# First stage of a decoder block on 8 cores: order of projection units, and which engine scales and evicts which block

## The diff under test

`first_units` puts K and Q of the own blocks ahead of V, and `first_schedule` begins at block 8 with up to eight quanta a block. Blocks with t % 4 == 3 are scaled by GpSimd in two passes: `xt` by the reciprocal root, in place, then by `gbc` into `xs`. ScalarE evicts blocks with t % 4 == 0, VectorE the other three of four. There are four buffers `xs` instead of two and nine `xt` instead of ten. The first weights are requested once the first x tile has landed; `gbc` is requested ahead of `ident`, and `sgc` and `lamv` later. The `ones` matmuls and the work on `c3` move behind attention, and the two small sums for lambda into the first stage.

```diff
@@ -22,7 +22,8 @@
 LAM_INIT = 0.8 - 0.6 * 1.0
 NEG = -30000.0
 VW = 130
-NX = 10
+NX = 9
+NXS = 4
 NP = 4
 NWB = 4
 
@@ -117,17 +118,20 @@
 
 def first_units():
 
-    return [u for i in range(4) for u in (i, 8 + i, 12 + i)] + [u for i in range(4, 8) for u in (i, 12 + i)]
+    return [0, 1, 2, 8, 9, 10, 3, 11] + [12, 13, 14, 15] + [u for i in range(4, 8) for u in (i, 12 + i)]
 
 
 def first_schedule():
 
 
-    done, out = 0, []
+    units, done, out = first_units(), 0, []
     for t in range(NB):
         groups = max(0, (t - 2) // 4)
-        ready = 24 * min(groups, 4) + 16 * max(0, groups - 4)
-        done = min(done + 6, ready)
+        ready = 0
+        while ready < NPROJ and (units[ready] % 4 + 4 * (4 <= units[ready] < 8 or units[ready] >= 16)) < groups:
+            ready += 1
+        if t >= 8:
+            done = min(done + 8, 8 * ready)
         out.append(done)
     return out
 
@@ -135,7 +139,8 @@
 def psum_uses():
 
     order, filled = [0, 1, 2, 3, 7, 4, 5, 6], [0] * 8
-    units = [("vb", hf, s) for hf in range(2) for s in range(NOWN)]
+    units = [("rw", hf) for hf in range(2)]
+    units += [("vb", hf, s) for hf in range(2) for s in range(NOWN)]
     units += [("za",) + x for x in tiles()]
     for n, x in enumerate(tiles()):
         units.append(("u",) + x)
...
@@ -232,7 +238,7 @@
                 if b_ == 0:
                     with es1a:
                         xt = [sbuf(es1a, "xt%d" % i, [128, D], F32) for i in range(NX)]
-                        xs = [sbuf(es1a, "xs%d" % i, [128, D], BF16) for i in range(2)]
+                        xs = [sbuf(es1a, "xs%d" % i, [128, D], BF16) for i in range(NXS)]
                         st0 = sbuf(es1a, "st0", [128, 4 * NB], F32)
                         gbc = sbuf(es1a, "gbc", [128, D], F32)
             P = [sbuf(es1, "P%d" % i, [128, 2, 512], BF16) for i in range(NP)]
...
@@ -302,8 +310,6 @@
         s_full = [semaphore("s_full%d" % i) for i in range(8)]
         s_empty = [semaphore("s_empty%d" % i) for i in range(8)]
         s_wsb = semaphore("s_wsb")
-        s_rw = semaphore("s_rw")
-        s_c3 = semaphore("s_c3")
         s_vbs = semaphore("s_vbs")
         s_on = semaphore("s_on")
         s_vn = semaphore("s_vn")
@@ -381,25 +387,32 @@
 
         def ht_done(eng, t):
 
-            if t % 2 == 0:
-                eng.wait_ge(s_hta, t // 2 + 1)
+            if t % 4 == 0:
+                eng.wait_ge(s_hta, t // 4 + 1)
             else:
-                eng.wait_ge(s_htd, t // 2 + 1)
+                eng.wait_ge(s_htd, t - t // 4)
+
+        def scaled(eng, t):
+
+            if t % 4 == 3:
+                eng.wait_ge(s_xp, t // 4 + 1)
+            else:
+                eng.wait_ge(s_xs, t + 1 - (t + 1) // 4)
 
 
         def sp_program():
             e = nc.sync
             for t in range(NB):
                 if t == 1:
+                    e.dma_start(out=gbc[:], in_=ng_d[:].partition_broadcast(128)).then_inc(s_gbc, 16)
                     e.dma_start(out=ident[:], in_=ident_d[:, :]).then_inc(s_const, 16)
-                    e.dma_start(out=sgc[:], in_=sgc_d[:, :]).then_inc(s_const, 16)
-                    e.dma_start(out=gbc[:], in_=ng_d[:].partition_broadcast(128)).then_inc(s_gbc, 16)
+                if t == NX:
+                    e.dma_start(out=sgc[:], in_=sgc_d[:, :]).then_inc(s_sgc, 16)
                     e.dma_start(out=lamv[:], in_=lam_d[:].partition_broadcast(128)).then_inc(s_lamv, 16)
-                if t == NX:
                     e.dma_start(out=trim[:], in_=tri_d[:, :]).then_inc(s_mask_c, 16)
                     e.dma_start(out=bias[:], in_=bias_d[:, :]).then_inc(s_bias, 16)
                 if t >= NX:
-                    e.wait_ge(s_xs, t - NX + 1)
+                    scaled(e, t - NX)
                 e.dma_start(out=xt[t % NX][:], in_=x_d[t * 128:(t + 1) * 128, :]).then_inc(s_x[t % NX], 16)
 
             e.dma_start(out=wst[:], in_=wst_d.rearrange("g s t -> s g t")).then_inc(s_c2, 16)
@@ -447,10 +460,21 @@
                                 "(dc p) c -> p dc c", p=128)).then_inc(s_wh[n % NWB], 16)
 
             v_ones(0)
+
+            e.wait_ge(s_x[0], 16)
             pair_weights(0)
-
-            e.wait_ge(s_hta, NOWN)
-            e.wait_ge(s_htd, NOWN)
+            e.wait_ge(s_gbc, 16)
+            for t in range(3, NB, 4):
+                e.wait_ge(s_rc, t + 1)
+                if t >= NXS:
+                    e.wait_ge(s_tp, t - NXS + 1)
+                e.tensor_tensor(out=xt[t % NX][:], in0=xt[t % NX][:],
+                                in1=st0[:, 4 * t + 3:4 * t + 4].to_broadcast([128, D]), op=ALU.mult).then_inc(s_xq, 1)
+                e.wait_ge(s_xq, t // 4 + 1)
+                e.tensor_tensor(out=xs[t % NXS][:], in0=xt[t % NX][:], in1=gbc[:], op=ALU.mult).then_inc(s_xp, 1)
+
+            e.wait_ge(s_hta, NB // 4)
+            e.wait_ge(s_htd, NB - NB // 4)
             v_ones(1)
             pair_weights(1)
             e.wait_ge(s_mask_c, 16)
@@ -481,11 +505,11 @@
             e = nc.tensor
 
             def transposes(t):
-                e.wait_ge(s_xs, t + 1)
+                scaled(e, t)
                 if t >= 4:
                     ht_done(e, t - 4)
                 for dc in range(8):
-                    mm = e.transpose(tbank(t % 4)[:, dc, :], xs[t % 2][:, dc * 128:(dc + 1) * 128], ident[:])
+                    mm = e.transpose(tbank(t % 4)[:, dc, :], xs[t % NXS][:, dc * 128:(dc + 1) * 128], ident[:])
                 mm.then_inc(s_tp, 1)
 
             def quantum(p, k):
@@ -560,7 +584,6 @@
                 p, (G, j, which, c0, c1, i_d) = STEPS[n]
                 if n == 0:
                     e.wait_ge(s_vones, 2)
-                    e.wait_ge(s_c3, 1)
                 elif n == FIRST[p]:
                     e.wait_ge(s_vones, 4)
                     e.wait_ge(s_pev, evicted(p, 19))
@@ -576,7 +599,7 @@
                 if PVS[n + 1] > PVS[n]:
                     mm.then_inc(s_pv, 1)
 
-            e.wait_ge(s_const, 32)
+            e.wait_ge(s_const, 16)
             sched = first_schedule()
             for t in range(NB):
                 transposes(t)
@@ -584,13 +607,6 @@
                     quantum(0, k)
             for k in range(sched[-1], NQUANTA):
                 quantum(0, k)
-
-            e.wait_ge(s_wsb, 1)
-            e.wait_ge(s_pev, NPROJ // 2)
-            e.wait_ge(s_pea, NPROJ // 2)
-            for hf in range(2):
-                mm = e.matmul(bank(4 + hf), lhsT=ones[:], rhs=wsb[:, 4 * hf:4 * hf + 4, :], start=True, stop=True)
-            mm.then_inc(s_rw, 1)
             qk(0)
             for n in range(NSTEPS):
                 p = STEPS[n][0]
@@ -624,6 +640,12 @@
 
             e.wait_ge(s_exp, NSTEPS)
             e.wait_ge(s_pev, evicted(NH - 1, NPROJ - 1))
+
+            e.wait_ge(s_wsb, 1)
+            for hf in range(2):
+                b = ready(("rw", hf))
+                e.matmul(bank(b), lhsT=ones[:], rhs=wsb[:, 4 * hf:4 * hf + 4, :], start=True, stop=True
+                         ).then_inc(s_full[b], 1)
             for hf in range(2):
                 e.wait_ge(s_wh[hf], 32)
                 for s in range(NOWN):
@@ -726,7 +748,7 @@
                     square(i)
                 if 0 <= i - 1 < NB:
                     root(i - 1)
-                if 0 <= i - 3 < NB and (i - 3) % 2 == 0:
+                if 0 <= i - 3 < NB and (i - 3) % 4 == 0:
                     evict(i - 3)
 
                 units = sched[i - 4] // 8 if i >= 4 else 0
@@ -835,10 +857,12 @@
                 c4 = 4 * t
                 e.wait_ge(s_rt, t + 1)
                 e.reciprocal(out=st0[:, c4 + 3:c4 + 4], in_=st0[:, c4 + 2:c4 + 3]).then_inc(s_rc, 1)
+                if t % 4 == 3:
+                    return
                 e.wait_ge(s_rc, t + 1)
-                if t >= 2:
-                    e.wait_ge(s_tp, t - 1)
-                e.scalar_tensor_tensor(out=xs[t % 2][:], in0=xt[t % NX][:], scalar=st0[:, c4 + 3:c4 + 4], in1=gbc[:],
+                if t >= NXS:
+                    e.wait_ge(s_tp, t - NXS + 1)
+                e.scalar_tensor_tensor(out=xs[t % NXS][:], in0=xt[t % NX][:], scalar=st0[:, c4 + 3:c4 + 4], in1=gbc[:],
                                        op0=ALU.mult, op1=ALU.mult).then_inc(s_xs, 1)
 
             def evict(t):
@@ -904,8 +928,15 @@
                     mean_square(i - 1)
                 if 0 <= i - 2 < NB:
                     normalize(i - 2)
-                if 0 <= i - 3 < NB and (i - 3) % 2 == 1:
+                if 0 <= i - 3 < NB and (i - 3) % 4:
                     evict(i - 3)
+                if i == 24:
+                    e.wait_ge(s_lamv, 16)
+                    e.scalar_tensor_tensor(out=junkp[:, 0:64], in0=lamv[:, 0:64], scalar=1.0, in1=lamv[:, 64:128], op0=ALU.mult,
+                                           op1=ALU.mult, accum_out=lamw[:, 0:1]).then_inc(s_lamp, 1)
+                    e.wait_ge(s_lamp, 1)
```

(32 more changed lines are left out.)

## What the kernel has to compute

```python
h = rms_norm(x, norm_g[l])                       # x: (4, 4096, 1024) float32
proj = jnp.einsum('bsd,dc->bsc', h, w_in[l])     # w_in: 1024 x 9216
q, k, v, z_a, u, vb, z_b, g_a, g_b = jnp.split(proj, split_idx, axis=-1)
o = diff_attention(qh, kh, vh, lam, slopes)      # 8 heads, two softmax maps each, causal, ALiBi
y_a = rms_norm(o, subln_g[l]) * (1.0 - lam_init) * silu(z_a)
y_b = gelu(u) * (w_causal @ layer_norm(gelu(vb), ln_g, ln_b) + b_s) * silu(z_b)
merged = sigmoid(g_a) * (y_a @ w_a) + sigmoid(g_b) * (y_b @ w_b)
return rms_norm(x + merged @ w_out, final_g)
```

## The kernel as it stood

| what | value |
|---|---|
| time, median of 3 runs | 1342.26 us (1339.61 to 1343.51) |
| the profiled execution | 1340.3 us, its span 1339.1 us |
| spans of the 8 cores | 1332.6 to 1339.1 us |
| TensorE busy (matmul) | 1233.5 us, 92% |
| ScalarE, VectorE, GpSimd busy | 712.5, 565.4, 132.3 us |
| share of TensorE in the chain that ended last | 81% |

### One profiled run, no edit

One profiled execution on the slowest core, in us unless ns is written; L12 is line 12 of the kernel. 1 busy time (PEld: TensorE's weight loads), 2 busy tenths in 40 slices (PEclk: granted clock), 3 DMA queues, 4 the chain that ended last, 5 costly groups with the idle time before them and its releaser, 6 DMA issues.

```text
span 1339.1 us, 27350 instructions; the slowest of 8 cores (1332.6 to 1339.1 us)
## 1 busy us (share of the span) xinstructions
PE 1233.5 (92%) x9886; PEld 682.9 (51%) x9886; DVE 565.4 (42%) x1041; ACT 712.5 (53%) x1131; POOL 132.3 (10%) x184
## 2 busy tenths in 40 slices
PE   1687999999999999999898979999999999999997
PEld 1454566566566456456464644444555444444443
DVE  3583223323422422533435467840347521233367
ACT  4585777777777777667565564433333211111143
POOL 1001001002001101101011151000000001101000
PEclk9798999999999999999999967999999999999999
DMA  9854000002100000400000072224235204175024
GB/s 214 248 150 49 1 2 2 1 2 27 23 1 2 1 1 2 49 1 2 1 2 1 2 92 36 32 32 57 38 81 110 48 1 63 50 140 63 1 80 173
DMA packets 64193, 63.05 MB, mean 47 GB/s; under 512 B 2880, under 2 KB 53440, under 8 KB 64064
## 3 DMA queue, kind: packets, MB, share of 16 engines
q0 software_dynamic: 49920, 25.17, 15.6%
q1 hardware_dynamic: 14144, 36.12, 8.5%
HBM read 78.06 MB, written 8.39 MB: 65 GB/s over the span
## 4 chain that ended last, share of the span: by engine, by line
PE 81%; ACT 6%; issue 4%; DVE 4%; DMA 4%; POOL 1%; ACTq 0%; DVEq 0%; POOLq 0%
PE psall L621 29%; PE psall L555 13%; PE psall L516 12%; PE psall L522 9%; PE psall L539 9%; ACT sb_P L753 5%; PE psall L632 4%; PE psall L683 4%; DMA sb_wV<-w_in 4%; POOL sb_P L472 1%; DVE sb_KT L858 1%; PE psall L648 1%; PE psall L658 1%; PE psall L488 0%; ACT sb_junk L695 0%
## 5 line engine op out<-in xcount | busy, mean ns | idle before, releaser
L753 ACT ACTIVATE sb_P<-psall,sb_bias 128x256 bf16<-128x256 f32 (+3 forms) x696 | 498.9, 749 | 209.8 <-PE psall L539 206.1
L555 PE MATMUL psall<-sb_V,sb_P 128*128 128x130 bf16 x3192 | 278.8, 223 | 40.5 <-ACT sb_P L753 21.9
L621 PE MATMUL psall<-sb_hT_own,sb_wh 128*128 128x512 bf16 x1280 | 294.5, 379 | 0.0
L555 PEld LDWEIGHTS psall<-sb_V,sb_P 128*128 128x128 bf16 x3192 | 207.9, 98 | 125.2 <-issue 84.0
L621 PEld LDWEIGHTS psall<-sb_hT_own,sb_wh 128*128 128x128 bf16 x1280 | 123.3, 98 | 139.9
L539 PE MATMUL psall<-sb_QT,sb_KT 64*128 64x512 bf16 (+3 forms) x1060 | 181.9, 341 | 0.0
L780 ACT ACTIVATE sb_tA<-psall 128x512 bf16<-128x512 f32 x96 | 57.3, 597 | 219.4 <-PE psall L621 219.3
L472 POOL TENSOR_TENSOR sb_P<-sb_P,sb_trim 128x256 bf16<-128x256 bf16 x128 | 89.0, 696 | 608.5 <-ACT sb_P L753 608.4
L861 DVE CAST sb_V<-psall 128x512 bf16<-128x512 f32 x58 | 40.1, 692 | 161.9 <-PE psall L522 161.9
L539 PEld LDWEIGHTS psall<-sb_QT,sb_KT 64*128 64x128 bf16 x1060 | 50.8, 93 | 88.7 <-issue 47.5
L858 DVE CAST sb_KT<-psall 128x512 bf16<-128x512 f32 x62 | 42.8, 690 | 110.0 <-PE psall L516 110.0
(11 more groups left out here) (119 smaller groups left out, 1009.1 us busy)
## 6 DMA issues: line engine op xcount, KB each, us to landing
sb_xt<-x SPq DMA_DIRECT2D x32, 512.0 KB, 15.8
sb_wh<-w_in POOLq DMA_DIRECT2D x24, 512.0 KB, 11.5
sb_o_n<-x SPq DMA_DIRECT2D x8, 512.0 KB, 10.3
sb_YA<-x SPq DMA_DIRECT2D x8, 512.0 KB, 11.0
out<-sb_o_n SPq DMA_DIRECT2D x16, 256.0 KB, 2.1
out<-sb_YA SPq DMA_DIRECT2D x16, 256.0 KB, 2.2
sb_wK<-w_in POOLq DMA_DIRECT2D x4, 512.0 KB, 11.1
sb_wQ<-w_in POOLq DMA_DIRECT2D x4, 512.0 KB, 13.2
```

The source lines that it names most:

```text
L555: mm = e.matmul(reg, lhsT=P[n % NP][:, m, i * 128:(i + 1) * 128], rhs=V[p % 2][:, NOWN * which + j, :], start=first, stop=False, skip_grou ...
L621: mm = e.matmul(bank(b), lhsT=wt[:, dc, c4 * 128:(c4 + 1) * 128], rhs=srcT[:, dc, tg * 512:(tg + 1) * 512], start=(dc == 0), stop=(dc == 7))
L753: ex = e.activation(out=P[n % NP][:, :, a:b], in_=S[:, :, a:b], func=AF.Exp, scale=0.125, bias=bias[:, col:col + 1])
```

## Measured

The kernel now needs 0.87% more time.

The ratio of the changed kernel to the kernel before is 1.0087, with a 95% interval of [1.0072, 1.0102]: about 11.7 us slower. The changed kernel took 1352.14, 1352.59 and 1355.21 us, against a median of 1341.57 us for the kernel before in 6 runs.

A forecast was written before the change was run, and what follows sets the result against it. VectorE was taken to bound the first stage from 60 us. Stage end 5.7 us later, less 4.3 given back, plus 1.0 for moved matmuls, gave about +2.4 us, with at most 1 us contention: 1345 us, range 1334 to 1354.

The forecast's parts named there:

- The sum: Whole kernel: 5.7 us later stage end, less 4.3 given back, plus 1.0 for moved matmuls, about +2.4 us.
- The wait for V's weights goes: First stage: TensorE's 11.6 us wait for wV disappears, as the new order needs V only at block 18.
- Two passes of GpSimd take about 5.0 us: First stage, every fourth block: each GpSimd pass over 1,024 elements about 2.5 us, both about 5.0.
- A round of four blocks takes about 11.5 us, seven rounds 80: First stage: passes, transposing, evicting, scalings and small terms make about 11.5 us against 8.8; seven rounds end at 100 us.
- GpSimd begins its first block at 20 us, and the stage ends 11.3 us after it begins its last: First stage: first GpSimd block ready at about 20 us; after seven rounds, GpSimd, transposes and three last units add 11.3.
- The stage ends 5.7 us later: End of first stage: TensorE finishes at 111.3 us instead of 105.6, 5.7 us later.
- The c3 work behind attention gives back 4.3 us and costs 1.0: Start of attention: exponentials start about 4.3 us sooner relative to the stage's end; moved matmuls cost 1 us behind attention.
- Contention between GpSimd and VectorE is no more than 1 us: First stage: GpSimd and VectorE working at once add no more than 1 us.
- If the two passes took 3.5 us, the kernel would end at about 1333 us: First-stage rival: passes 3.5 us, not 5, shorten rounds by 1.5 us; kernel about 1333 us; chance of over 0.3% faster 0.25.

## Review

### Why the prediction was right, and what it under-sized

The change was forecast to make the kernel slower, 1345 us in a range of 1334 to 1354. It took about 1352.6 us, a ratio of 1.0087 [1.0072, 1.0102] to 1341.6 us before: right in direction and in the mechanism, about 8 us short in size. The sum came to 2.4 us more than before; 11.7 us were measured, and the time lies inside the range by 1.4 us only.

**The main cause: VectorE and TensorE stand in order behind the block that GpSimd scales.** The prediction said that VectorE, working in program order, would stand at the eviction of every fourth block until GpSimd's two passes over it and its transposes are done. With VectorE scaling all blocks again and the rest of the change kept, the kernel took 1332.5 us, 0.9931 of the kernel before: the scaling of 8 blocks on GpSimd costs 21 us, give or take 4. Two runs split that. With GpSimd's work kept and only the evictions placed two blocks later, so that VectorE has more to do before it must wait, 15 of the 21 us came back (0.9972); that move also shifted ScalarE's and the projection evictions, whose share was not measured. With GpSimd's passes made but waited for by nobody, only about 7 of the 21 remained (0.9981 against 0.9931), about the 6 that the later evictions had left. And with one pass instead of two, 23 us came back (0.9912): the loss hangs on the length of GpSimd's work, 5.2 us for both passes, against the 2.3 us of work that VectorE has between the reciprocal and the eviction of the same block. The trace shows the stand itself, 3.6 us of VectorE and 3.3 us of TensorE in a round.

**Step by step.**

- *The wait for V's weights goes.* Right. TensorE's 11.6 us of idle time before the first V unit is gone. But it was in part traded for another: in the run with VectorE scaling all, ScalarE on core 3 waited 8.2 us for an x tile and TensorE 8.3 us for the block made of it, where before V's weights had held TensorE for 9.6 us on that core. Set beside the kernel before with only the c3 work moved (0.9931 and 0.9965), that run puts order, weights and the other parts of the first stage together at about 4.6 us, give or take 4. How much less it would be without the new wait was not measured.
- *Two passes of GpSimd take about 5.0 us.* The number is right: 1.89 and, beside a scaling of VectorE, 3.13 us, with the gap between them 5.17. In part that is luck: with no scaling beside them the two took 4.4 us (1.89 and 2.34, with the gap), and the rest is time in which GpSimd waits its turn, which the prediction had priced elsewhere. The estimate scaled a small multiply of 256 elements (0.667 us) to 1,024. The Trainium skill's GPSIMD Engine Reference, section 3.1, gives 4497 ns for a float32 addition of 2,048 elements, from which an estimate of 2.25 us for 1,024 follows; the trace has 2.34 us where VectorE is not scaling, 4% more, so it agrees.
- *A round of four blocks takes about 11.5 us, seven rounds 80.* This is the term that was mis-sized. Measured on core 3: 88.9 us, 12.7 a round. Most of the 8.9 us too many lie in three rounds. One of 14.5 us waited for an x tile, which ScalarE got only at 32.95 us after 6.0 us of standing. In those of 14.2 and 13.4 us TensorE was slow behind its wait, which the sum left out: after it had stood for 3.3 us, its transposes took 1.01 us instead of 0.61 and its next unit 3.07 instead of 1.89, while the granted clock was at the lower of its two levels (0.51 from 72.0 to 75.4 us, 0.50 from 85.6 to 89.0; 1.2 and not 2.4 GHz), and VectorE then stood again for TensorE's later transposes, 1.1 and 0.8 us. The round of 14.2 us also holds the two small sums for lambda that the change put there, 0.5 us. The clock alone does not explain it: the round of 11.9 us has such a stretch too.
- *GpSimd begins its first block at 20 us, and the stage ends 11.3 us after it begins its last.* 17.4 and 10.7 us: 3.2 us in favour of the change.
- *The stage ends 5.7 us later.* It ends 17.4 us later. Besides the rounds, the base was wrong: I took 105.6 us from the slowest core's trace, while four cores averaged 102.0 before, 3.6 us less.
- *The c3 work behind attention gives back 4.3 us and costs 1.0.* Right, as far as the noise lets it be seen: forecast was 3.3 us net, and alone on the kernel before it gained 4.7 us net (0.9965 [0.9951, 0.9980], 2.7 to 6.6 us).
- *Contention between GpSimd and VectorE is no more than 1 us.* Wrong. With passes that nobody waits for it cost about 7 us. The traces show its form: a pass of GpSimd and a scaling of VectorE take turns. Of the scalings that began during a pass, nearly all ended 1.07 to 1.10 us behind its end, and the second passes that began during a scaling ended 2.2 us behind that scaling (cores 0 to 3 of four kernels). In the changed kernel VectorE's scalings lost only 2.0 us in all (24 times 1370 instead of 1285 ns), because VectorE stood still through most of each pass; six of the eight second passes were 0.8 us longer, and that lies on the chain. The two costs cannot be added cleanly: taking the wait away makes more scalings meet a pass, and each then waits for the pass's end, in one case 3.3 us for a scaling of 1.28.
- *If the two passes took 3.5 us, the kernel would end at about 1333 us.* This was the way to the other side that the prediction named. With a single pass of 1.89 us the kernel took 1330.5 us, so the dependence on the length of GpSimd's work was seen rightly.

What stays open: how much of the 12.7 us round is the lower clock, how much the order of the projection evictions, and how much the wait for the x tile; none of the three was isolated by a run of its own.

### What to carry to other kernels

Before handing a share of a busy engine's work to a slower one, compare the slower engine's latency with the work that the busy engine has, in program order, before it must touch that result; throughput (5 us of GpSimd in 12 us) says nothing about it. Look also whether the two engines can do that work at the same time: here they took turns, and the work on a block that costs VectorE 1.28 us took GpSimd 4.2 us (1.89 and 2.34), and most scalings that met it waited for its pass to end. If the latency is longer, move the consumer later in the program, or shorten the handed work, before moving more of it. Undoing single parts of a bundled change pays: here the other parts together made the kernel 9 us faster, and the one part hid them.

### What the runs showed of the hardware

- GpSimd's multiply of 128x1024 float32 took 1.89 us where one input was a broadcast column, and 2.34 us with two full inputs, when VectorE was not scaling.
- VectorE's scaling with two full inputs from SBUF took 1.28 us alone. Beside such a multiply the two took turns. A scaling that began during a pass ended about 1.08 us after the pass, so it took anything from 1.3 us to 3.3 us. A two-input pass that began during a scaling ended 2.2 us after the scaling, so it mostly took 3.13 to 3.18 us; a broadcast pass that began during a scaling took 2.94 us instead of 1.89, and kept its 1.89 us where it had begun within 0.05 us of the scaling.
- VectorE's evictions from PSUM did not join in this: beside a pass they took 0.69 us at most, as against 0.68 alone.
- The Trainium skill's GPSIMD Engine Reference, section 8, says that GpSimd shares its SBUF interfaces with VectorE, with contention for VectorE instructions that have two SBUF inputs. The traces agree, and add the form and the size: one waits for the other, and a scaling takes up to 2.6 times as long.
